# Sixteen modulation blocks of the second layer move from TensorE to GpSimd

### What does this kernel compute?

```python
def modulation(cvec, w_mod, b_mod):
    m = (jax.nn.silu(cvec) @ w_mod + b_mod)[..., None, :]
    return jnp.split(m, MOD_CHUNKS, axis=-1)

def layer(x, cvec, p, ctx):
    sh1, sc1, g1, sh2, sc2, g2 = modulation(cvec, p['w_mod'], p['b_mod'])
    h = rmsnorm(x, p['norm1_g']) * (1.0 + sc1) + sh1
    mix, ctx_tensors = token_mixers(h, p, ctx)
    x = x + g1 * mix
    h = rmsnorm(x, p['norm2_g']) * (1.0 + sc2) + sh2
    x = x + g2 * (jnp.square(jax.nn.relu(h @ p['w_mlp1'])) @ p['w_mlp2'])
    return x, ctx_tensors
```

### What was edited?

The 16 blocks of "mod2" leave the ring. Each is loaded into one of three places of its own, and GpSimd multiplies its two 128-row halves by each vector and adds the products up over eight halves, into one sum of 128 x 512 for each vector. After four blocks TensorE sums over the partitions, with a stationary tile that has a single column of ones, into the same bank as before. These sums stand behind units 13, 25, 37 and 50. The loads stand behind those of units 1 (three), 14, 17, 20, ..., 50.

```diff
-NEXT_MOD = {6 * n + 5: range(MOD_GAP + 4 * n, MOD_GAP + 4 * n + 4) for n in range(7)}
+NEXT_MOD = {6 * n + 5: range(MOD_GAP + 4 * n, MOD_GAP + 4 * n + 4) for n in range(3)}
+POOL_BLOCKS = 32 - MOD_START - LATE
+POOL_PLACES = 3
+POOL_AFTER = {1: range(POOL_PLACES)}
+POOL_AFTER.update({3 * p + 5: range(p, p + 1) for p in range(POOL_PLACES, POOL_BLOCKS)})
+HOT_AFTER = {13: 0, 25: 1, 37: 2, 50: 3}
...
+    put("hot", np.tile(np.eye(1, 63, 31, dtype=np.float32), (P, 1)))
...
+                    for p in POOL_AFTER.get(j, ()) if later else ():
+                        if p == 0:
+                            sp.wait_ge(m_ready, (l + 1) * KT)
+                        if p >= POOL_PLACES:
+                            sp.wait_ge(block_summed, p - POOL_PLACES + 1)
+                        k0, c0 = (l + 1) * D + (p % 4) * 256, (p // 4 + 4) * 512
+                        sp.dma_start(pool_w[p % POOL_PLACES].rearrange("p (k n) -> p k n", k=2),
+                                     w_mod_r[k0:k0 + 256, c0:c0 + 512].rearrange("(k p) n -> p k n", p=P))\
+                            .then_inc(pool_loaded[p % POOL_PLACES], 16)
...
+                def sum_products(n):
+
+                    dst = seg_ps[:, 1, :]
+                    pe.wait_ge(block_summed, 4 * n + 4)
+                    for q in range(4):
+                        v, cols = (q % 2, slice(256 * (q // 2), 256 * (q // 2) + 256)) if n else (q % 2, slice(0, 512))
+                        row = hot[:, 31 - 4 * n - v:63 - 4 * n - v] if n or q < 2 else c4[:, 30:62]
+                        ins = nc.tensor.matmul(dst[32 * q:32 * q + 32, cols], row, mod_sum[:, v, cols], start=n == 0, stop=False,
+                                               skip_group_check=True)
+                    ins.then_inc(sum_read, 1)
...
+                        if l + 1 < DEPTH and 16 * q + j in HOT_AFTER:
+                            sum_products(HOT_AFTER[16 * q + j])
...
+                            if b == 0:
+                                dve.wait_ge(block_summed, POOL_BLOCKS)
...
+                def next_block(p):
+
+                    weights = pool_w[p % POOL_PLACES].rearrange("p (k n) -> p k n", k=2)
+                    pool.wait_ge(pool_loaded[p % POOL_PLACES], 16 * (p // POOL_PLACES + 1))
+                    for k in range(2):
+                        a = 2 * (p % 4) + k
+                        w = weights[:, k, :]
+                        by = [csil[:, v, a:a + 1].to_broadcast([P, 512]) for v in range(2)]
+                        if a == 0:
+                            if p:
+                                pool.wait_ge(sum_read, p // 4)
+                            nc.gpsimd.tensor_tensor(mod_sum[:, 0, :], w, by[0], ALU.mult)
+                            link(nc.gpsimd.tensor_tensor(mod_sum[:, 1, :], w, by[1], ALU.mult))
+                            continue
+                        link(nc.gpsimd.tensor_tensor(mod_term, w, by[0], ALU.mult))
+                        link(nc.gpsimd.tensor_tensor(w, w, by[1], ALU.mult))
+                        link(nc.gpsimd.tensor_tensor(mod_sum[:, 0, :], mod_sum[:, 0, :], mod_term, ALU.add))
+                        ins = nc.gpsimd.tensor_tensor(mod_sum[:, 1, :], mod_sum[:, 1, :], w, ALU.add)
+                        if k == 0:
+                            link(ins)
+                    ins.then_inc(block_summed, 1)
+                    pool.wait_ge(block_summed, p + 1)
+
                 if l + 1 < DEPTH:
+                    pool.wait_ge(csil_ready, 1)
+                    for p in range(POOL_BLOCKS):
+                        next_block(p)
                     square_sum(l + 1, 0)
```

More of the change, by code:

```diff
@@ L97, in unit_order @@
         out += run(l, "z", 8) + run(l, "gsb", 2, 2) + run(l, "so", 8) + run(l, "wo", 8)
-        mods = run(l + 1, "mod1", 16) + run(l + 1, "mod2", 32 - MOD_START - LATE) if l + 1 < DEPTH else []
+        mods = run(l + 1, "mod1", 16) if l + 1 < DEPTH else []
         out += mods[0:MOD_GAP]
@@ L181 @@
 for _name, _n in (("ident", P), ("upper", P), ("lower", P), ("ones", P), ("mask1", P), ("mask2", P),
-                  ("rope", 2 * 2 * HD), ("edge", 4 * 16), ("comb", 16), ("eps", 1), ("slot", 10), ("after", P)):
+                  ("rope", 2 * 2 * HD), ("edge", 4 * 16), ("comb", 16), ("eps", 1), ("slot", 10), ("hot", 63), ("after", P)):
     CONST[_name] = (_c, _c + _n)
@@ L286, in backbone_step @@
         bc_cm = sb("bc_cm", [P, 4, CVW])
-        b_tm = sb("b_tm", [P, TT, 2 * P])
-        cbs = sb("cbs", [P, TT, P])
+        bt_cb = sb("bt_cb", [P, TT * 3 * P])
+        b_tm = bt_cb[:, 0:TT * 2 * P].rearrange("p (t n) -> p t n", t=TT)
+        cbs = bt_cb[:, TT * 2 * P:].rearrange("p (t n) -> p t n", t=TT)
         skips = sb("skips", [P, 2, TT, HG])
@@ L334, in backbone_step @@
                    dts[:].rearrange("p i n -> p (i n)")[:, 0:1024]]
+        pool_w = [arena_g[:, 4 * T + 1024 * s:4 * T + 1024 * s + 1024] for s in range(POOL_PLACES)]
+        mod_sum = bt_cb[:, 0:1024].rearrange("p (v n) -> p v n", v=2)
+        mod_term = bc_cm[:].rearrange("p j t -> p (j t)")[:, 1024:1536]
+        hot = const("hot")
         gate = [arena_g[:, k * T:(k + 1) * T] for k in range(4)]
@@ L428, in backbone_step @@
         mods_done = sem("mods_done")
+        pool_loaded = [sem(f"pool_loaded{s}") for s in range(POOL_PLACES)]
+        block_summed, sum_read = sem("block_summed"), sem("sum_read")
         early_loaded = [sem(f"early_loaded{e}") for e in range(len(EARLY))]
@@ L655, in _ @@
                     params_in(l + 1)
-                    later = [("mod1", i) for i in range(16)] + [("mod2", i) for i in range(32 - MOD_START - LATE)]
+                    later = [("mod1", i) for i in range(16)]
                     for name, i in later[0:MOD_GAP]:
```

### What did one profiled run look like?

The page is one execution under the profiler, slowest core; times in us unless marked ns, Lnnn a source line. Parts: engine busy times, 40 slices in busy tenths (PEclk is TensorE's granted clock), DMA queues, the critical chain, the costliest instruction groups (busy, mean ns, idle before and its releaser), DMA issues.

```text
span 1449.6 us, 21022 instructions
## 1 busy us (share of the span) xinstructions
PE 1428.4 (99%) x8337; PEld 1315.2 (91%) x8337; DVE 887.1 (61%) x1471; ACT 659.2 (45%) x1167; POOL 116.6 (8%) x114
## 2 busy tenths in 40 slices
PE   6999999999999999999999999999999999999998
PEld 3898888888899999999989998888889999999998
DVE  5687565765566646464666875667646675556562
ACT  4646544333635425252536565443436453434352
POOL 0001103140001000000010111042300010000000
PEclk9999999999999999999999999999999999999999
DMA  9665325545345666666435432324243343434341
GB/s 349 194 220 175 121 73 160 160 145 152 110 130 182 210 205 225 227 203 204 130 80 187 129 107 74 89 72 131 73 131 111 122 127 121 131 117 130 120 129 44
DMA packets 187336, 210.27 MB, mean 145 GB/s; under 512 B 10798, under 2 KB 156006, under 8 KB 187238
## 3 DMA queue, kind: packets, MB, share of 16 engines
q1 hardware_dynamic: 187238, 208.93, 46.0%
HBM read 204.97 MB, written 3.93 MB: 144 GB/s over the span
## 4 chain that ended last, share of the span: by engine, by line
PE 91%; DVE 5%; ACT 2%; DMA 1%; issue 1%; SPq 0%; ACTq 0%; DVEq 0%
PE bank L726 24%; PE bank L727 23%; PE bank L728 23%; PE bank L744 2%; PE bank L745 2%; PE bank L746 2%; DVE tb L1788 2%; PE y_ps L1022 1%; PE bank L768 1%; PE seg_ps L907 1%; PE y_ps L933 1%; PE seg_ps L768 1%; PE y_ps L1053 1%; DVE wlo L1632 1%; PE y_ps L923 1%; DMA dts<-in_w_mod_dram 1%
## 5 line engine op out<-in xcount | busy, mean ns | idle before, releaser
L1632 DVE TENSOR_TENSOR wlo<-raw,whi 128x1024 fp32r<-128x1024 f32 (+1 forms) x288 | 353.1, 1233 | 229.5 <-ACT whi L1202 228.0
L726 PE MATMUL bank<-ahi,whi 128*128 128x384 f32 (+1 forms) x1280 | 442.5, 346 | 0.5 <-DVE wlo L1632 0.4
L727 PE MATMUL bank<-alo,whi 128*128 128x384 f32 (+1 forms) x1280 | 433.0, 338 | 0.0
L728 PE MATMUL bank<-ahi,wlo 128*128 128x384 f32 (+1 forms) x1280 | 432.8, 338 | 0.0
L1202 ACT CAST whi<-raw 128x1024 fp32r<-128x1024 f32 (+1 forms) x288 | 296.0, 1035 | 298.3 <-PE bank L728 175.6
L726 PE MATMUL bank<-bhi,whi 128*128 128x384 f32 x768 | 263.8, 343 | 0.0
L727 PE MATMUL bank<-blo,whi 128*128 128x384 f32 x768 | 259.4, 338 | 0.0
L728 PE MATMUL bank<-bhi,wlo 128*128 128x384 f32 x768 | 259.4, 338 | 0.0
L726 PEld LDWEIGHTS bank<-ahi,whi 128*128 128x128 f32 x1280 | 241.2, 188 | 11.5 <-issue 8.6
L727 PEld LDWEIGHTS bank<-alo,whi 128*128 128x128 f32 x1280 | 241.4, 189 | 3.0 <-issue 2.4
L728 PEld LDWEIGHTS bank<-ahi,wlo 128*128 128x128 f32 x1280 | 241.1, 188 | 0.0
(11 more groups left out here) (281 smaller groups left out, 1434.9 us busy)
## 6 DMA issues: line engine op xcount, KB each, us to landing
raw<-in_w_mlp_dram SPq DMA_DIRECT2D x128, 512.0 KB, 3.6
raw<-in_w_in_dram SPq DMA_DIRECT2D x104, 512.0 KB, 3.8
raw<-in_w_mod_dram SPq DMA_DIRECT2D x76, 512.0 KB, 6.3
raw<-in_w_ssd_o_dram SPq DMA_DIRECT2D x16, 512.0 KB, 3.4
raw<-in_w_out_dram SPq DMA_DIRECT2D x16, 512.0 KB, 3.4
arena_s<-in_w_mod_dram SPq DMA_DIRECT2D x12, 512.0 KB, 6.2
raw<-in_w_pool_o_dram SPq DMA_DIRECT2D x8, 512.0 KB, 3.5
raw<-in_w_attn_o_dram SPq DMA_DIRECT2D x8, 512.0 KB, 3.4
```

The costliest lines, as they stand in the source:

```text
L726: nc.tensor.matmul(dst, uh[:, k, tm_cols(m)], hi[k0 + k], start=first and k == 0, stop=False)
L727: nc.tensor.matmul(dst, uh[:, k, tm_cols(m)], lo[k0 + k], start=False, stop=False)
L728: ins = nc.tensor.matmul(dst, ul[:, k, tm_cols(m)], hi[k0 + k], start=False, stop=last and k == 3)
L1632: nc.vector.tensor_tensor(rest, full, top.bitcast(F32), ALU.subtract).then_inc(lo_ready, 1)
```

### How long did it take before?

| | |
|---|---|
| median of three runs | 1450.61 us (1449.99 to 1451.86) |
| profiled execution: time, span | 1451.42 us, 1449.6 us |
| TensorE matmul busy | 1428.4 us, 99% |
| VectorE, ScalarE busy | 887.1 us, 61%; 659.2 us, 45% |
| GpSimd busy | 116.6 us, 8% |
| granted TensorE clock | 0.999 |
| DMA | 210.27 MB, mean 145 GB/s |
| chain that ended last | TensorE 91%, VectorE 5%, ScalarE 2% |

### What was predicted before the run?

The prediction took TensorE to bound the kernel in the first layer's MLP. Its sum was 1450.6 - 8.0 (groups removed) + 3.1 (sums added) + 2.6 (first sum's wait) = 1448.3 us, stated as 1448.0, between 1443.5 and 1457.0.

### Did it help?

Slower: a run takes 1.4% more time than it did.

The changed kernel took 1472.18 us (median of 4 runs, 1469.92 to 1473.17) beside 1450.3 us for the kernel before: a ratio of 1.0145, 95% interval 1.0133 to 1.0156, so 21.9 us slower. The profiled execution has a span of 1471.4 us.

The account below looks back on a forecast made before the run.

Parts of the forecast that it names:

- VectorE has slack for some interference: On VectorE beside GpSimd's new operations: some interference fits in its slack, with no term for it in the sum.
- GpSimd's operations at 1.10 and 1.39 us: On GpSimd: products take 1.10 us, sums 1.39 us; eight operations with 0.1 us signalling each make 10.8 us a block.
- The wait at the first sum: On TensorE behind unit 13: block 3 is done near 531, so a wait of about 3 us, 2.6 in the sum.
- The exchange on TensorE: In the first layer's MLP: four groups removed save 8.0 us, four sums added cost 3.1 us, net gain 4.9 us.
- The way to slower: GpSimd and VectorE disturb each other, operations take 1.9 us, TensorE waits at every sum: near 1470 us; slower given 0.32.

### Why was the prediction wrong?

**The main cause.** GpSimd's products and additions read SBUF, and while they run, VectorE's operations with two SBUF inputs are held up: the weight split (the weight less its high part gives the low part) took 1.57 us and not 1.23, the low part of the hidden rows 1.03 and not 0.56. VectorE could not keep pace in the up halves of the MLP, and TensorE waited for it for 14.3 us at three turns from an up half to a down half. With GpSimd's operations cut to 16 columns the kernel took 1446.3 us and not 1472.2; with fills of 1024 columns in their place, which only write, it took 1446.1 us. In both TensorE waited for no engine and the split stayed at 1.23 us. So the change gives 4.2 us by what it moves off TensorE, and loses 25.9 us by what GpSimd does. Of these, 19.8 are the hold-up of VectorE and the low clock behind it: with the four sums moved back, so that none waited for GpSimd, the kernel still took 1466.1 us, and TensorE waited for VectorE's low parts for 14.6 us. The other 6.1 us are the first sum's wait for GpSimd.

The Trainium skill, SBUF — State Buffer, section Who interferes with whom, has this: a VectorE instruction with two SBUF inputs contends with a GpSimd instruction that reads SBUF, and not with one that only writes it. The runs here agree: the split took 1569 ns beside reads and 1229 ns beside fills, and the operation of which one input lies in PSUM took 548 ns before and 544 ns after.

**Where the 25.9 us lie.** From the run with narrow operations to the changed kernel, TensorE issues 46 matmuls less in 500 to 540 us (235 and 189), 66 less in 580 to 620 (236 and 170) and 38 less in 660 to 700 (233 and 195). At 0.176 us each that is an estimate of 8.1, 11.6 and 6.7 us, 26.4 in all. The waits in them are 5.4 (3.8 for the first sum, 1.6 for VectorE), 8.7 and 4.1 us, 18.1 in all. Of the other 8, rows place about 6.6 in TensorE's time at the lower of its two clock levels: behind the waits of 3.8, 8.7 and 4.1 us, 9, 16 and 10 matmuls stand 0.32 us apart and not 0.176 (some more in part), and the first sum took 1.86 us and not 1.00. Behind the wait of 1.6 us there is none of it. So about a fourth of the loss is not in any wait, but in the clock behind it. This division is read from the trace; no run had the waits without the clock.

**"VectorE has slack for some interference."** The prediction dismissed VectorE with this sentence and put its interference at nothing in the sum. This step failed, and with it the forecast: the interference cost 19.8 us, the low clock behind the waits included. VectorE had been busy for 61.5 of 102 us in three up halves, 60%. But from 557 to 595 us of the changed kernel, an up half and the wait behind it, it was busy for 36.8 of 38, and the low parts that it made late were what TensorE waited for. Slack has to be counted in the half where the engine has the most to do and with the operations at the length they have when both engines run: per two units, 8.4 us, two splits and two each of copy, scaling, square and low part come to 6.1 us undisturbed. With the average lengths of the changed kernel (1.57 us for a split, 1.03 for squares and low parts) it is 8.7 us, and with those that the timeline shows while GpSimd never stops (about 2.1 and 1.3) about 11. Both are estimates from the rows, and both are over 8.4.

**GpSimd's operations at 1.10 and 1.39 us.** Forecast from rows of the kernel before. Undisturbed they are near that (1.04 and 1.27 us at the least), but they took 1.34 to 1.64 us on average, since they are held up too; a block of eight comes to about 12.6 us with the 0.08 us between them, not 10.8. The kernel before had a sign of it. Among its GpSimd products of 128x512, one group took 1810 ns on average and not 1097: one of these, at 262.93 us, took 2.08 us, just behind a weight split of VectorE that had begun at 262.88 and took 1.23, and another did the same at 320.81 behind a split at 320.77.

**The wait at the first sum.** Forecast as about 3 us, from a load that lands at 520 and a block ready at 531; GpSimd began at 522.2, the block was ready at 534.7, and the wait was 3.8 us. Put into the sum as 2.6 us, it cost more: with the sums moved two to three units back the kernel took 1466.1 us, so the wait and the low clock that followed it were worth 6.1 us.

**The exchange on TensorE.** Forecast as a gain of 8.0 - 3.1 = 4.9 us. A group takes 1.85 us and its step, the first sum 1.00 and the others 0.57 each, 2.7 in all; 4.2 us (2.9 to 6.7) were measured with GpSimd's operations narrow. This part of the sum held.

**The way to slower.** As its strongest rival the prediction had GpSimd and VectorE disturb each other, GpSimd's operations at 1.9 us, and about 1470 us. That names the right disturbance, but the time is right by luck, for the path is wrong: TensorE was to wait for GpSimd at every sum. The operations took 1.34 to 1.64 us, and three of the four sums waited for nothing. The damage came through the engine that the change does not touch.

**What stays open.** The same GpSimd operations beside an otherwise unchanged kernel cost 10.6 us, and in the changed kernel with later sums 19.8 us against the one with narrow operations. The rest of 9.2 us I put down, without a run that shows it, to TensorE having less to do while VectorE is late (work taken off an engine gives nothing where that engine waits for another) and to GpSimd overlapping the up halves more (37.3 of the 40 us from 540 on, and 30.3); how it divides was not tried. With six of the 16 blocks in the up halves alone the loss was 1.6 us, and in the down halves alone 0.8 us with an interval that holds zero, so the cost isn't proportional to the work. That it starts when VectorE's lag outgrows its slack before a turn would fit these numbers, but isn't shown: the two halves' times don't differ beyond their intervals.

### What carries over to other kernels?

Before work goes to an idle GpSimd, list VectorE's operations with two SBUF inputs in the same stretch, lengthen them (here by 0.7 to 1.1 us each while GpSimd never stopped, its own operations taking 1.04 to 1.27 us alone), and see whether VectorE still keeps pace in the busiest part of the stretch, not on its average. An idle GpSimd next to a VectorE that is 60% busy wasn't free, since both read SBUF. And a wait of a tightly fed TensorE can cost more than its length: those of 3.8 us and more had low-clock matmuls behind them, those of 1.6 us had none.

### What did the runs show of the hardware that I had not expected?

- A GpSimd operation that only writes is free for VectorE: 120 fills of 128x1024 at 0.95 us left the split at 1229 ns. One that reads is not: 1569 ns.
- One input in PSUM is enough to be out of it: 548 ns before, 544 ns after, beside 558 and 1034 ns for the same shape with both inputs in SBUF.
- The hold-up goes both ways: GpSimd's additions ran from 1.27 us up to 2.37 us.
- A wait of 3.8 us of TensorE cost 6.1 us, with the low clock behind it.
